# Gate and up products of a SwiGLU layer computed with Strassen's seven products

**Profiler page.** One profiled execution on the slowest core, in us unless ns is written; L12 is line 12 of the kernel. 1 busy time (PEld: TensorE's weight loads), 2 busy tenths in 40 slices (PEclk: granted clock), 3 DMA queues, 4 the chain that ended last, 5 costly groups with the idle time before them and its releaser, 6 DMA issues.

```text
span 1648.9 us, 26531 instructions; the slowest of 8 cores (1647.7 to 1648.9 us)
## 1 busy us (share of the span) xinstructions
PE 1613.3 (98%) x9318; PEld 795.7 (48%) x9318; DVE 751.8 (46%) x1227; ACT 599.6 (36%) x1021; POOL 232.3 (14%) x321
## 2 busy tenths in 40 slices
PE   6999999999999999999999999999999999999997
PEld 2444444444444655555565654444444444444444
DVE  4414223312376576745665664554542422331138
ACT  3320111011346776766575655423421011001133
POOL 3100100010252222200000000003311001001023
PEclk9999999999999999999999999999999999999999
DMA  8430321063243001122121212552125012405105
GB/s 243 60 63 14 60 44 31 14 102 52 43 159 98 8 14 21 21 46 49 27 46 33 40 27 49 115 147 64 26 39 83 13 26 43 66 1 89 27 0 205
DMA packets 29600, 95.22 MB, mean 58 GB/s; under 512 B 3232, under 2 KB 5408, under 8 KB 26912
## 3 DMA queue, kind: packets, MB, share of 16 engines
q0 software_dynamic: 23472, 65.19, 23.1%
q1 hardware_dynamic: 6000, 28.34, 4.8%
HBM read 133.52 MB, written 16.78 MB: 91 GB/s over the span
## 4 chain that ended last, share of the span: by engine, by line
PE 95%; DVE 1%; issue 1%; DMA 1%; ACT 1%; POOL 1%; DVEq 0%; ACTq 0%; POOLq 0%
PE bank L365 18%; PE bank L377 18%; PE bank L404 18%; PE bank L528 10%; PE bank L542 5%; PE bank L427 4%; PE bank L613 4%; PE bank L634 3%; PE bank L659 3%; PE bank L597 2%; PE bank L621 2%; PE bank L645 2%; PE bank L578 1%; PE bank L457 1%; DMA s_hT<-xT 1%
## 5 line engine op out<-in xcount | busy, mean ns | idle before, releaser
L727 ACT ACTIVATE s_sg<-bank 128x512 f32<-128x512 f32 x176 | 105.0, 597 | 655.5 <-PE bank L365 652.5
L365 PE MATMUL bank<-s_xnT,s_wgu 128*128 128x512 bf16 x1408 | 335.5, 380 | 2.7 <-DVE s_xnT L994 2.4
L377 PE MATMUL bank<-s_xnT,s_wgu 128*128 128x512 bf16 x1408 | 332.6, 379 | 0.0
L1018 DVE TENSOR_TENSOR s_actT<-s_sg,bank 128x512 bf16<-128x512 f32 x176 | 120.7, 686 | 446.4 <-PE bank L377 438.9
L404 PE MATMUL bank<-s_actT,s_wd 128*128 128x512 bf16 (+1 forms) x1472 | 307.2, 370 | 0.0
L404 PEld LDWEIGHTS bank<-s_actT,s_wd 128*128 128x128 bf16 x1472 | 143.9, 98 | 160.3
L365 PEld LDWEIGHTS bank<-s_xnT,s_wgu 128*128 128x128 bf16 x1408 | 137.7, 98 | 170.4 <-issue 5.8
L377 PEld LDWEIGHTS bank<-s_xnT,s_wgu 128*128 128x128 bf16 x1408 | 137.8, 98 | 166.1
L1040 DVE SCALAR_TENSOR_TENSOR s_hT<-bank,s_hT 128x512 f32<-128x512 f32 (+1 forms) x200 | 133.2, 669 | 141.0 <-PE bank L404 140.9
L528 PE MATMUL bank<-s_xnT,s_watt 128*128 128x512 bf16 x704 | 168.0, 379 | 0.0
L1174 DVE TENSOR_TENSOR s_tmp<-bank,s_bias 128x512 f32<-128x512 f32 (+1 forms) x200 | 102.0, 551 | 59.2 <-PE bank L578 45.0
(11 more groups left out here) (146 smaller groups left out, 1466.2 us busy)
## 6 DMA issues: line engine op xcount, KB each, us to landing
s_wgu<-wgu POOLq DMA_DIRECT2D x44, 512.0 KB, 6.3
s_wd<-wd POOLq DMA_DIRECT2D x44, 256.0 KB, 11.8
s_watt<-watt POOLq DMA_DIRECT2D x33, 256.0 KB, 3.6
hsp<-s_hT SPq DMA_DIRECT2D x4, 2048.0 KB, 8.2
s_hT<-hsp SPq DMA_DIRECT2D x4, 2048.0 KB, 11.6
s_hT<-xT POOLq DMA_DIRECT2D x6, 1024.0 KB, 16.2
outT<-s_hT SPq DMA_DIRECT2D x6, 1024.0 KB, 4.2
s_whg<-whg POOLq DMA_DIRECT2D x8, 512.0 KB, 9.5
```

Of the source, the lines that this page charges most:

```text
L365: i = h.matmul(banks[gb][:], lhsT=w[:, kc * 128:(kc + 1) * 128], rhs=xnT[:, kc, tsl(tt)], start=kc == 0, stop=kc == 7)
L377: i = h.matmul(banks[ub][:], lhsT=w[:, (8 + kc) * 128:(9 + kc) * 128], rhs=xnT[:, kc, tsl(tt)], start=kc == 0, stop=kc == 7)
L727: h.activation(out=sg[f][n % 2][:], in_=banks[n % 2][:], func=AF.Silu).then_inc(s["silu%d" % f], 1)
L1018: h.tensor_tensor(out=actT[f][:, j - FFN_GROUPS[gi][0], tsl(tt)], in0=sg[f][n % 2][:], in1=banks[2 + n % 2][:], op=ALU.mult).then_inc(s["h ...
```

**Starting point.**

| what | value |
|---|---|
| time, median of 3 | 1650.07 us |
| span of the profiled execution (slowest core; its cores: 1647.7 to 1648.9) | 1648.9 us |
| TensorE busy | 1613.3 us (98%), 9318 matmuls |
| VectorE busy | 751.8 us (46%) |
| ScalarE busy | 599.6 us (36%) |
| GpSimd busy | 232.3 us (14%) |
| granted TensorE clock, by core | 0.996 to 0.999 |
| chain that ended last | PE 95%, of it gate (L365), up (L377) and down (L404) 18% each |
| load of one chunk's gate and up weights, 512 KB, from issue to landing (median) | 6.3 us |
| matmuls of gate, up, down (both layers) | 1408, 1408, 1472 |

**Reference program.**

```python
h = x + 0.5 * swiglu(rmsnorm(x), w_gate_up1, w_down1)
u = rmsnorm(h)
h = h + mixer(u)                       # HGRN2 branch, dilated attention, gates, output projection
h = h + 0.5 * swiglu(rmsnorm(h), w_gate_up2, w_down2)
out = rmsnorm(h)

def swiglu(x, w_gate_up, w_down):      # w_gate_up: 1024 x 5632, w_down: 2816 x 1024
    a, b = split(x @ w_gate_up, 2)
    return (silu(a) * b) @ w_down
```

**Modification.** Chunks 0 and 1 stay as they were (for each of the 4 token tiles, 8 units in all). The other 20 chunks are taken in pairs p = 1 to 10, and the token tiles in pairs q = 0, 1. For each (p, q) the gate is a 2x2 block product (two chunks, two token tiles, two halves of the contraction), made of seven products of 4 matmuls each, where eight such products stood before; the up likewise. The sums and differences of weights (5 tiles of 128x1024 per pair) are computed by GpSimd, in bf16, two of them in place; the sums of tokens (10 tiles of 128x2048 per layer) by VectorE, four of them in place of the plain values. ScalarE copies four banks per block for the gate and four for the up, VectorE adds or subtracts three times for each, and the products that appear in two results are passed on by accumulating on banks that another engine wrote. SiLU and the multiplication stay, four each per block. The down products are now in four groups (4, 6, 6 and 6 chunks) and use four banks in turn throughout. The weight buffers are four tiles in place of three, and the loads go by pairs. The order lists are new, with gate, up and down as separate streams (f, h, e in the first layer, g, i, j in the second), token sums X and V, weight sums W and U.

The core of the diff (the up streams mirror the gate's, with banks 4 to 7):

```diff
-FFN_GROUPS = ((0, 1, 2, 3, 4, 5, 6), (7, 8, 9, 10, 11, 12, 13), (14, 15, 16, 17, 18, 19, 20, 21))
+FFN_GROUPS = ((0, 1, 2, 3), (4, 5, 6, 7, 8, 9), (10, 11, 12, 13, 14, 15), (16, 17, 18, 19, 20, 21))
+NP = NJ // 2
+NBLK = 2 * (NP - 1)
+PRODUCTS = (3, 4, 1, 5, 2, 7, 6)
...
+    wgu = [[place("wgu%d_%d" % (f, i), [128, 2048], BF16, X0 + o) for i, o in enumerate((28672, 57344, 73728, 77824))] for f in range(2)]
+    wsm = [[[place("wsm%d_%d_%d" % (f, b, i), [128, 2, 512], BF16, X0 + o) for i, o in enumerate(offs)]
+            for b, offs in enumerate(((98304, 100352, 102400), (61440, 63488, 104448)))] for f in range(2)]
+    xsm = [[[place("xsm%d_%d_%d" % (f, q, i), [128, 4, 512], BF16, X0 + o) for i, o in enumerate(offs)]
+            for q, offs in enumerate(((65536, 69632, 81920), (86016, 90112, 94208)))] for f in range(2)]
+    ff = [[place("ff%d_%d" % (f, i), [128, 512], F32, X0 + i * 2048) for i in range(8)] for f in range(2)]
...
+    def raw_of(f, p, g):
+        ra, rb = wgu[f][2 * (p % 2)], wgu[f][2 * (p % 2) + 1]
+        g0 = g * 1024
+        return ra[:, g0:g0 + 512], ra[:, g0 + 512:g0 + 1024], rb[:, g0:g0 + 512], rb[:, g0 + 512:g0 + 1024]
+    def weights_of(f, p, g, m):
+        w11, w12, w21, w22 = raw_of(f, p, g)
+        sums = [t[:, g, :] for t in wsm[f][p % 2]]
+        return {1: sums[0], 5: sums[1], 2: sums[2], 3: w11, 4: w22, 7: w12, 6: w21}[m]
+    def moving_of(f, q, m):
+        ta, tb = tsl(2 * q), tsl(2 * q + 1)
+        return {1: xsm[f][q][0], 3: xsm[f][q][1], 4: xsm[f][q][2], 2: xnT[:, 0:4, ta], 5: xnT[:, 4:8, tb],
+                6: xnT[:, 0:4, tb], 7: xnT[:, 4:8, ta]}[m]
...
+            for blk, p, q in blocks():
+                done = 32 * group_of(2 * p)
+                for m in PRODUCTS:
+                    product_ready(f, p, q, m)
+                    if m == 3:
+                        if blk:
+                            pe.wait_ge(s["gact"], ffn_base(f, "gact") + 8 * (blk - 1) + 3)
+                        else:
+                            pe.wait_ge(s["ln%d" % (2 * f)], 4)
+                        bank = 1
+                    elif m == 4:
+                        if blk:
+                            pe.wait_ge(s["gact"], ffn_base(f, "gact") + 8 * (blk - 1) + 4)
+                        elif f:
+                            pe.wait_ge(s["xn2"], 32)
+                        else:
+                            pe.wait_ge(s["ln0"], 4)
+                        if done:
+                            pe.wait_ge(s["res"], ffn_base(f, "res") + done - 1)
+                        bank = 2
+                    elif m == 1:
+                        pe.wait_ge(s["gdve"], ffn_base(f, "gdve") + 3 * blk + 1)
+                        bank = 0
+                    elif m == 5:
+                        pe.wait_ge(s["gact"], ffn_base(f, "gact") + 8 * blk + 1)
+                        bank = 1
+                    elif m == 2:
+                        pe.wait_ge(s["gdve"], ffn_base(f, "gdve") + 3 * blk + 1)
+                        bank = 2
+                    else:
+                        pe.wait_ge(s["gact"], ffn_base(f, "gact") + 8 * blk + 2)
+                        bank = 0 if m == 7 else 3
...
+        def product(f, p, q, g, m, bank, done):
+            w, x_ = weights_of(f, p, g, m), moving_of(f, q, m)
+            for kc in range(4):
+                i = h.matmul(banks[bank][:], lhsT=w[:, kc * 128:(kc + 1) * 128], rhs=x_[:, kc, :], start=m in (3, 4) and kc == 0, stop=kc == 3,
+                             skip_group_check=True)
+            i.then_inc(done, 1)
...
+            for blk, p, q in blocks():
+                done = 32 * group_of(2 * p)
+                act.wait_ge(s["gprod"], ffn_base(f, "gprod") + 7 * blk + 1)
+                if blk:
+                    act.wait_ge(s["gdve"], ffn_base(f, "gdve") + 3 * (blk - 1) + 1)
+                h.activation(out=ff[f][0][:], in_=banks[1][:], func=AF.Copy).then_inc(s["gact"], 1)
+                yield
+                act.wait_ge(s["gprod"], ffn_base(f, "gprod") + 7 * blk + 3)
+                if blk:
+                    act.wait_ge(s["gdve"], ffn_base(f, "gdve") + 3 * blk)
+                if done:
+                    act.wait_ge(s["res"], ffn_base(f, "res") + done)
+                h.activation(out=banks[3][:], in_=banks[0][:], func=AF.Copy).then_inc(s["gact"], 1)
+                yield
+                act.wait_ge(s["gprod"], ffn_base(f, "gprod") + 7 * blk + 4)
+                if blk:
+                    act.wait_ge(s["shid"], ffn_base(f, "shid") + 4 * (blk - 1) + 1)
+                else:
+                    act.wait_ge(s["hid"], ffn_base(f, "hid") + 8)
+                h.activation(out=ff[f][3][:], in_=banks[1][:], func=AF.Copy).then_inc(s["gact"], 1)
+                yield
+                act.wait_ge(s["gprod"], ffn_base(f, "gprod") + 7 * blk + 5)
+                if blk:
+                    act.wait_ge(s["shid"], ffn_base(f, "shid") + 4 * (blk - 1) + 2)
+                h.activation(out=ff[f][4][:], in_=banks[2][:], func=AF.Copy).then_inc(s["gact"], 1)
+                yield
+                act.wait_ge(s["gdve"], ffn_base(f, "gdve") + 3 * blk + 2)
...
+        def ffn_gate(f):
+            for blk, p, q in blocks():
+                dve.wait_ge(s["gact"], ffn_base(f, "gact") + 8 * blk + 1)
+                dve.wait_ge(s["gprod"], ffn_base(f, "gprod") + 7 * blk + 2)
+                if blk == 0:
+                    dve.wait_ge(s["silu"], ffn_base(f, "silu") + 8)
+                h.tensor_tensor(out=banks[0][:], in0=ff[f][0][:], in1=banks[2][:], op=ALU.add).then_inc(s["gdve"], 1)
+                yield
+                dve.wait_ge(s["gact"], ffn_base(f, "gact") + 8 * blk + 3)
+                dve.wait_ge(s["gprod"], ffn_base(f, "gprod") + 7 * blk + 6)
+                if blk:
+                    dve.wait_ge(s["shid"], ffn_base(f, "shid") + 4 * (blk - 1) + 3)
+                h.tensor_tensor(out=ff[f][2][:], in0=banks[0][:], in1=ff[f][3][:], op=ALU.subtract).then_inc(s["gdve"], 1)
+                yield
+                dve.wait_ge(s["gact"], ffn_base(f, "gact") + 8 * blk + 4)
+                dve.wait_ge(s["gprod"], ffn_base(f, "gprod") + 7 * blk + 7)
+                if blk:
+                    dve.wait_ge(s["shid"], ffn_base(f, "shid") + 4 * blk)
+                h.tensor_tensor(out=ff[f][5][:], in0=banks[3][:], in1=ff[f][4][:], op=ALU.subtract).then_inc(s["gdve"], 1)
+                yield
...
+            for blk, p, q in blocks():
+                ja, jb, ta, tb = 2 * p, 2 * p + 1, 2 * q, 2 * q + 1
+                dve.wait_ge(s["uact"], ffn_base(f, "uact") + 4 * blk + 1)
+                dve.wait_ge(s["uprod"], ffn_base(f, "uprod") + 7 * blk + 2)
+                if blk == 0:
+                    dve.wait_ge(s["hid"], ffn_base(f, "hid") + 8)
+                h.tensor_tensor(out=banks[6][:], in0=ff[f][1][:], in1=banks[5][:], op=ALU.add).then_inc(s["udve"], 1)
+                yield
...
+                dve.wait_ge(s["uprod"], ffn_base(f, "uprod") + 7 * blk + 6)
+                dve.wait_ge(s["shid"], ffn_base(f, "shid") + 4 * blk + 1)
+                h.tensor_tensor(out=ff[f][6][:], in0=banks[6][:], in1=ff[f][6][:], op=ALU.subtract).then_inc(s["udve"], 1)
+                yield
+                dve.wait_ge(s["udve"], ffn_base(f, "udve") + 3 * blk + 2)
+                dve.wait_ge(s["gact"], ffn_base(f, "gact") + 8 * blk + 6)
+                h.tensor_tensor(out=act_slot(f, ja, ta), in0=ff[f][2][:], in1=ff[f][6][:], op=ALU.mult).then_inc(s["shid"], 1)
+                yield
+                dve.wait_ge(s["uprod"], ffn_base(f, "uprod") + 7 * blk + 7)
+                dve.wait_ge(s["shid"], ffn_base(f, "shid") + 4 * blk + 2)
+                h.tensor_tensor(out=ff[f][7][:], in0=banks[7][:], in1=ff[f][7][:], op=ALU.subtract).then_inc(s["udve"], 1)
+                yield
...
+                for out, in0, in1, op in ((xsm[f][q][1][:], x12, x22, ALU.subtract),
+                                          (xsm[f][q][2][:], x21, x11, ALU.subtract),
+                                          (xsm[f][q][0][:], x11, x22, ALU.add),
+                                          (x21, x21, x22, ALU.add),
+                                          (x12, x11, x12, ALU.add)):
+                    if out is x21:
+                        dve.wait_ge(s["gate"], ffn_base(f, "gate") + 4 * q + 4)
+                        dve.wait_ge(s["up"], ffn_base(f, "up") + 4 * q + 4)
+                        dve.wait_ge(s["xsum"], ffn_base(f, "xsum") + 5 * q + 3)
+                    h.tensor_tensor(out=out, in0=in0, in1=in1, op=op).then_inc(s["xsum"], 1)
+                    yield
...
+        def weight_sums(f):
+            for p in range(1, NP):
+                b = p % 2
+                ra, rb = [wgu[f][2 * b + i][:, :].rearrange("p (g h c) -> p g h c", g=2, h=2) for i in range(2)]
+                for i in range(2):
+                    pool.wait_ge(s["wgu%d_%d" % (f, 2 * b + i)], 16 * (p // 2 + 1))
+                if p >= 3:
```

(176 more changed lines are left out.)

290 lines of the change are left out of this document (190 added, 100 removed), and 2 rows, old and new, of the table SEMS.

**Predicted.** TensorE was taken to bound the kernel where the change acts: 1650 - 69 + 31 = 1612 us, put at 1606 us since some waits may be hidden. Range 1588 to 1636 us, with 0.90 for faster by over 0.2%.

**Outcome.** Slower: a run takes 6.0% more time than it did.

The kernel after takes 1750.8 us (median) beside 1650.1 us before: ratio 1.0604, 95% interval 1.0588 to 1.0621. It is 101 us slower, where 1606 us was forecast. One of its four executions took 1902.9 us, with one die at a granted clock of 0.86 to 0.88; ratios leave such executions out, and rows are read from an undisturbed die.

What follows compares the result with a forecast made beforehand.

Steps and rivals of the forecast that it cites:

- 320 matmuls fewer, 69 us: Gate and up, 20 blocks per layer: 56 matmuls in place of 64 each, at 0.2155 us, all on the path.
- Both fit: Inside a 12.1 us block: VectorE's 6.9 us and ScalarE's 7.2 us fit if the other stream covers waits of about 1.3 us.
- GpSimd's sums, at most 12.7 us per pair: Five 128x1024 weight sums per pair on GpSimd; with the load's 6.3 us they fit into a pair's 24.1 us.
- The way to slower: GpSimd's sums doubling beside busy VectorE: about 33 us per pair, 9 us each over some 14 pairs; chance of slower 0.07.
- Eight changes to down products at 1.5 us: Switches from blocks to down products, each waiting for the last block's copy, add and multiply: 12 us lost.
- 40 blocks at 0.2 us: Small waits inside the blocks of both layers: 8 us lost.
- The first layer's start, 6 us: Wait for the last token tile, normalised only at 59 us, covered by 2 chunks in place of 3.
- The 3 us at the second layer's start: Loss estimated at the second layer's start, given alongside the 6 us at the first layer's.
- the 2 us at the end: Loss from shorter down products under the last norms.
- the forecast's 31 us: All expected losses together, set against the 69 us gain: 6, 3, 12, 8 and 2 us.

**Why the prediction was wrong.**

The main cause of the 101 us is that GpSimd's weight sums hold up VectorE's multiplications. In a block the multiplication of SiLU and up now has both inputs in SBUF, where one was in a PSUM bank before. While GpSimd runs its sums, which read SBUF, such an operation gets on only when a sum, or a whole run of sums, has ended: of 160, which take 0.69 us when undisturbed, single ones lasted up to 21.4 us, through ten sums in a row, and together they took 127 us more than they should. TensorE waited 67 us for them ahead of the down products and 46 us more on adds and copies (27.1, 11.5 and 7.0 us), and its granted clock fell from 0.998 to 0.964. With the sums cut to 2 columns of 512, the sums' values left out and every wait kept, the ratio to the kernel before fell from 1.060 to 0.980, 133 us; 110 us of it are these waits, which fell from 113 to 3 us. With fills in place of the sums, on the same tiles and for nearly the same busy time of GpSimd (420 us), it was 0.978, and no multiplication beside a fill took over 0.694 us: the writes and the load do not do it, the sums' reads do, as far as a fill and a sum can be compared. With two of the four multiplications reading a bank in place of SBUF it was 1.002, and those two were never above 0.690 us. With the sums on VectorE, so that GpSimd reads nothing for them, the whole computation took 0.994 of the time before.

The Trainium skill, page "SBUF — State Buffer", section "Who interferes with whom", states that "a DVE instruction with two SBUF inputs contends with a GpSimd instruction that reads SBUF", not with one that only writes it, and that one with at most one SBUF input, outside VectorE's two-port modes, does not contend. These runs agree on all three: up to 21.4 us beside sums, at most 0.694 us beside fills, and at most 0.690 us with one input in a bank.

Point by point:

- **320 matmuls fewer, 69 us.** Right: gate and up lost 320 matmuls, and with the sums cut short TensorE was busy for 198 of 200 us in the second layer's blocks, with 917 matmuls, 0.218 us each.
- **"Both fit": VectorE 6.9 us, ScalarE 7.2 us in a block of 12.1 us.** This is the step that failed: the sums on GpSimd were given no cost for VectorE, and they cost it 127 us. The engines' times were each held against the block as if they were independent. The durations were taken from multiplications with one input in a bank, and the diff's new operands (`ff`, `ff`) were not asked what else reads there. The size of each operation alone was right (0.69 and 0.60 us).
- **GpSimd's sums, at most 12.7 us per pair.** Right in size: 221 us for 20 pairs, 11.0 us per pair. Their price was not their length but what they held up.
- **The way to slower: sums that take twice as long beside a busy VectorE, 1705 us.** It named the right pair of engines and the wrong loser. GpSimd's sums kept 2.1 to 2.3 us on the mean, and VectorE stood still. A slower kernel was given 7 chances in 100. The sum behind it does not add up either: 6.3 + 2 x 12.7 us are 31.7 us per pair and not 33, and 14 pairs at 9 us are 126 us, which on 1606 us gives 1732 us; 1705 us comes out only without the other losses.
- **Eight changes to down products at 1.5 us, 40 blocks at 0.2 us.** Too much: 20 us were put down, and without the hold-up TensorE waited 3 us in the whole run on the last multiplication and the adds (1.2, 1.5 and 0.4 us). The order covers the chains.
- **The first layer's start, 6 us.** About 4 us: at 100 us, TensorE had done 365 matmuls before and 348 with the sums cut short, 17 matmuls at the 0.2155 us that one takes in the kernel before. The last token tile was also normalised earlier, at 50.4 us in the kernel after in place of 59.1 us. The 3 us at the second layer's start and the 2 us at the end were not measured apart.
- **Not priced: the start of the mixer.** From the first matmul of its projection to the last of the output projection it took 708.7 us before and 732.0 us after, 729.1 us with the sums cut short, with nearly the same matmuls in it (5043 weight loads before, 5051 in both others). The traces suggest a reason, which no run tested: the mixer's first weights lie where the sums of tokens and two of the weight buffers lie, and their loads, which were issued from 319 us on with one of eight left for 485 us, now go out between 453 and 516 us, in the same stretch as the stores of the residual stream; in the 40 us that follow 510 us TensorE is busy for 30, and the DMA engines for 85% of the time.

Without the hold-up the change would have brought 1617 us (0.9797 x 1650.1), 11 us from the forecast and inside its range. Of the 36 us between that and 1650 - 69 us, the start and the mixer account for 24 to 27; the other 9 to 12 us were not traced. That the forecast's 31 us come so near these 36 us is luck in part: 20 of the 31 us hardly arose, and the 20 us and more at the mixer were not priced.

**What to carry to other kernels.**

Before work is moved to GpSimd, go through the VectorE operations that run beside it and look for those with both inputs in SBUF: a pair of busy times that fits is no answer, since these two engines are not independent there. If they meet, leave one of VectorE's inputs in its PSUM bank (the ratio went from 1.060 to 1.002 with two of the four operations changed; all four were not tried) or put the other work on VectorE itself (0.994). When only the mean of a group has risen and its median has not, ask for the longest single ones and lay the other engines' timelines beside them.

**What the runs showed of the hardware that was not expected.**

A VectorE operation with two SBUF inputs can wait through a whole run of GpSimd operations, not just one: 21.39 us beside ten sums of about 2.1 us, although it is shown to start 0.08 us ahead of the first. A pause between the sums, made by waiting for each one's end, cut the longest to 3.28 us, and that kernel still took 1.022 of the time before. In other places of the kernel after it got its turn between sums without a pause, and then a pair of sums took longer too, as this timeline shows; what decides between the two was not found. The Trainium skill, page "SBUF — State Buffer", section "SBUF: two separate sides", has the engine that starts first hold what the two share for its whole instruction, while the other blocks. The 21.39 us go beyond that: VectorE is shown to start first, and it waits for ten instructions.

```profile
311.14 2.12 POOL L1577 TENSOR_TENSOR s_wsm<-s_wgu,s_wgu 128x1024 bf16<-128x1024 bf16 x1 [8.27 <-DMA s_wgu<-wgu]
311.30 2.51 DVE L1256 TENSOR_TENSOR s_actT<-s_ff,s_ff 128x512 bf16<-128x512 f32 x1
313.23 5.09 POOL L1577 TENSOR_TENSOR s_wsm<-s_wgu 128x1024 bf16<-128x1024 bf16 x2
313.73 2.60 DVE L1260 TENSOR_TENSOR s_actT<-s_ff,s_ff 128x512 bf16<-128x512 f32 x1
```

The long waits cost TensorE more than their length. The windows of the kernel after around the longest one (in the columns of the windows view above), and some weight loads in the second of them:

```profile
84.20:105.60 21.40, 0.50 (x3) 0.01 (x1) 21.40 (x2) 0.00 (x0) 20.80 (x11) 0.61 0.35 57
105.60:115.00 9.40, 9.14 (x34) 3.84 (x36) 5.99 (x9) 0.00 (x0) 0.00 (x0) 0.79 0.01 2
115.00:131.00 16.00, 15.95 (x75) 7.28 (x75) 13.02 (x19) 0.00 (x0) 0.00 (x0) 1.00 0.00 1
...
106.61 0.15 PEld L538 LDWEIGHTS bank<-s_actT,s_wd 128*128 128x128 bf16 x1 [0.28 <-issue]
107.04 0.15 PEld L538 LDWEIGHTS bank<-s_actT,s_wd 128*128 128x128 bf16 x1 [0.28 <-issue]
107.46 0.15 PEld L538 LDWEIGHTS bank<-s_actT,s_wd 128*128 128x128 bf16 x1 [0.28 <-issue]
```

The granted clock is 0.61 on the mean while TensorE idles and 0.79 in the 9.4 us after it, so that part of that stretch still ran at the lower of the two levels, 1.2 GHz. There the weight loads follow each other at 0.43 us, twice the 0.2155 us of a steady stretch, and the 9.4 us hold 36 of them in place of 44, a loss of about 1.7 us behind the 21 us.
